# A value product issued one unit later, ahead of the next unit's third transposing round

### What does this kernel compute?

```python
def block(qi):
    s = jnp.einsum('bqhmd,bkhmd->bhmqk', qi.astype(F32), kf) * (DH ** -0.5)
    p = jax.nn.softmax(s, axis=-1)
    a = p[:, :, 0] - lam * p[:, :, 1]
    return jnp.einsum('bhqk,bkhe->bqhe', a, vf)
...
o = o * lax.rsqrt(jnp.mean(jnp.square(o), axis=-1, keepdims=True) + LN_EPS)
```

### Which lines change?

The product of unit i - 2 is issued in the pass that turns unit i - 1, between the scores of unit i + 1 and the third round. In the third round the wait is for the eviction of the first round alone, and the next user of bank 6 waits for both the third round's eviction and the product's. ScalarE evicts the product of unit i - 3 where it evicted that of unit i - 2, in one more pass.

```diff
@@ a_t, on TensorE
             for r, b, k0, n in rounds(kind)[some]:
-                take(b)
+                if r == 2:
+                    q.wait_ge("ATv", i, 0)
+                else:
+                    take(b)
...
                 mm.then_inc(*q.up("AT", i, r))
-                frees[b] = [("ATv", i, r)]
+                frees[b] = [("ATv", i, r)] + (frees[b] if r == 2 else [])
@@ the passes on TensorE
             if i + 1 < NU:
                 scores(i + 1, 1)
+            if 2 <= i <= NU + 1:
+                pv(i - 2)
             if 1 <= i <= NU:
                 a_t(i - 1, slice(2, 3))
-                pv(i - 1)
@@ the passes on ScalarE
-        for i in range(NU + 2):
+        for i in range(NU + 3):
             if i < NU:
                 exps(i, 0)
-            if i >= 2:
-                o_ev(i - 2)
+            if i >= 3:
+                o_ev(i - 3)
```

### What did one profiled run look like?

How to read it: one execution, slowest core, us unless ns; L and a number is a source line. 1 busy time by engine, 2 the same in 40 slices (tenths; PEclk the granted TensorE clock), 3 DMA queues, 4 the chain that set the end, 5 groups by cost and what they waited for, 6 DMA issues and landing times.

```text
span 1930.4 us, 26623 instructions; the slowest of 8 cores (1907.9 to 1930.4 us)
## 1 busy us (share of the span) xinstructions
PE 1446.0 (75%) x8800; PEld 768.2 (40%) x8800; DVE 1067.8 (55%) x1784; ACT 803.9 (42%) x1580; POOL 89.7 (5%) x127
## 2 busy tenths in 40 slices
PE   0059997886779657667667767694599999999896
PEld 0035543333434453344444444342344444444342
DVE  0668886994387333766767777388323321111187
ACT  0533433332323553687888888322433311111021
POOL 0000000000210011000000000000000000000000
PEclk9989999897989878887898898798799999999998
DMA  9271427437983458621222221136221102033333
GB/s 148 90 156 60 107 93 169 125 135 184 244 172 102 132 169 178 130 59 34 58 49 44 58 59 45 55 108 152 60 44 22 23 23 49 18 66 66 87 118 122
DMA packets 89446, 184.11 MB, mean 95 GB/s; under 512 B 22872, under 2 KB 51416, under 8 KB 82656
## 3 DMA queue, kind: packets, MB, share of 16 engines
q1 hardware_dynamic: 65744, 120.59, 19.6%
q0 software_dynamic: 23568, 61.82, 19.3%
HBM read 181.92 MB, written 59.10 MB: 125 GB/s over the span
## 4 chain that ended last, share of the span: by engine, by line
PE 45%; DVE 19%; ACT 12%; DMA 11%; issue 9%; SPq 4%; DVEq 0%; ACTq 0%; POOL 0%; POOLq 0%
PE m_ps L701 8%; ACT m_X L942 5%; PE m_ps L616 4%; PE m_ps L690 4%; PE m_ps L472 4%; DVE m_X L1229 3%; PE m_ps L653 3%; ACT m_Y L741 3%; PE m_ps L519 3%; PE m_ps L334 3%; DVE m_stats L1088 2%; DMA m_H<-lk 2%; DMA m_Y<-s_opW 2%; PE m_ps L460 2%; DMA m_Y<-s_opQ 2%
## 5 line engine op out<-in xcount | busy, mean ns | idle before, releaser
L741 ACT ACTIVATE m_Y<-m_ps 128x512 bf16<-128x512 f32 (+6 forms) x411 | 230.5, 588 | 207.2 <-PE m_ps L616 57.6
L1367 DVE TENSOR_REDUCE m_nmx<-m_ps 128x1 f32<-128x1280 f32 (+1 forms) x192 | 217.0, 1131 | 63.2 <-PE m_ps L519 45.3
L942 ACT ACTIVATE m_X<-m_ps,m_nmx 128x1280 bf16<-128x1280 f32 (+1 forms) x192 | 199.3, 1038 | 16.1 <-DVE m_rz L1374 12.0
L701 PE MATMUL m_ps<-m_X,m_wr 128*128 128x512 bf16 x768 | 175.2, 381 | 2.5 <-DMA m_X<-m_U 2.5
L1229 DVE TENSOR_TENSOR m_X<-m_Y 128x1024 f32<-128x1024 f32 x128 | 151.1, 1221 | 18.8 <-DMA s_opQ<-m_X 12.2
L519 PE MATMUL m_ps<-m_X 128*128 128x512 bf16 (+1 forms) x384 | 109.7, 402 | 63.7 <-ACT m_X L942 60.8
L1500 DVE SCALAR_TENSOR_TENSOR m_Y<-m_ps,m_bfno,m_X 128x512 bf16<-128x512 f32 x48 | 36.0, 750 | 216.5 <-PE m_ps L701 216.5
L741 ACT ACTIVATE m_X<-m_ps 128x128 f32<-128x128 f32 (+4 forms) x184 | 73.2, 408 | 158.3 <-PE m_ps L371 49.4
L535 PE MATMUL m_ps<-m_identb,m_X 128*128 128x128 bf16 x704 | 106.5, 233 | 20.1 <-ACT m_junk L961 13.0
L1037 ACT ACTIVATE m_X<-m_ps 128x512 f32<-128x512 f32 x48 | 28.7, 597 | 218.4 <-PE m_ps L690 218.4
L701 PEld LDWEIGHTS m_ps<-m_X,m_wr 128*128 128x128 bf16 x768 | 75.4, 98 | 94.6 <-issue 5.2
(11 more groups left out here) (189 smaller groups left out, 2340.4 us busy)
## 6 DMA issues: line engine op xcount, KB each, us to landing
m_wr<-wmod POOLq DMA_DIRECT2D x12, 1024.0 KB, 19.7
m_wr<-win_e POOLq DMA_DIRECT2D x12, 1024.0 KB, 15.8
m_X<-xin SPq DMA_DIRECT2D x24, 512.0 KB, 4.6
s_opW<-m_Y SPq DMA_DIRECT2D x16, 512.0 KB, 3.0
s_opQ<-m_X SPq DMA_DIRECT2D x32, 256.0 KB, 3.9
m_Y<-s_opW SPq DMA_DIRECT2D x16, 512.0 KB, 5.6
m_Y<-s_opQ SPq DMA_DIRECT2D x16, 512.0 KB
m_wr<-win_o POOLq DMA_DIRECT2D x8, 1024.0 KB, 12.4
```

The costliest lines, as they stand in the source:

```text
L701: mm = e.matmul(K.bank(b), lhsT=wf[:, kt, (ot % 2) * 128:(ot % 2 + 1) * 128], rhs=K.mixedT[:, kt, ts], start=(kt == 0), stop=(kt == 15))
L741: e.activation(out=out, in_=in_, func=AF.Copy, scale=scale).then_inc(*q.up(*label))
L942: e.activation(out=K.Pm[i % 2][m][:, 0:n], in_=K.bank(3 * m, 3)[:, 0:n], func=AF.Exp, bias=K.nmx[:, c:c + 1], scale=1.0, accum_out=K.Z[:, ...
L1367: e.reduce_max(out=K.nmx[:, c:c + 1], in_=K.bank(3 * m, 3)[:, 0:256 if kind else 1280], axis=AX.X, negate=True).then_inc(*q.up("nm", i, m))
```

### How long did it take before?

| | |
|---|---|
| median of 2 runs | 1936.24 us (1933.9 to 1938.57) |
| profiled execution | 1931.99 us, span 1930.4 us on its slowest core |
| TensorE busy | 1446.0 us (75% of the span) |
| VectorE busy | 1067.8 us (55%) |
| ScalarE busy | 803.9 us (42%) |
| ScalarE in slices 17 to 25, in tenths | 6 8 7 8 8 8 8 8 8 |
| granted TensorE clock in these slices, in tenths | 8 8 7 8 9 8 8 9 8 |

### What happened to the run time?

Slower: a run takes 2.3% more time than it did.

| | before | after |
|---|---|---|
| median time | 1936.92 us (10 runs) | 1981.23 us (11 runs) |
| ratio | | 1.0231, 95% interval 1.0201 to 1.026 |
| profiled execution | 1931.99 us | 1990.98 us |
| span of core 1 | 1930.4 us | 1970.1 us |
| granted clock of core 1, 800 to 1200 us | 0.88 | 0.80 |

A period is the time from one unit's first exponential to the next unit's, read off ScalarE's timeline; the last unit has none. Ratios leave out runs in which one die ran at a lower clock than the other; in the last experiment this leaves two runs against three of before. Core 1 was the slowest of the profiled execution before and core 7 after, so I compare core 1 with core 1: its span grew by 39.7 us, its attention by 471.2 - 428.9 = 42.3 us. The cost lies in the long units, and the short ones gave 7.7 us back.

What follows compares the result with a forecast made beforehand. A loop through ScalarE and TensorE was taken to bound the attention in long units; 64 x (0.75 x 0.55 + 0.25 x 1.07) = 43 us added, nothing saved or added elsewhere, gave 1978 us, range 1958 to 1996.

Steps and rivals of the forecast that it cites:

- The place on the loop: Long units: product put between scores and third round, where ScalarE already waits, so its whole issue time is added, about 0.55 us.
- 0.55 us per unit at full clock: Long units: added issue time of ten product matmuls, 0.72 us less the last result's latency; weighted 0.75 over 64 units.
- The removed wait of 47.1 us saves nothing: Product's wait for the third eviction, 47.1 us in all, lies off the loop, as the scores wait for the exponential anyway.
- TensorE's own stream: Rival: TensorE sets the pace, the 47.1 us are saved, about 1889 us; faster by over 2% had chance 0.03.
- A quarter of the long units at the lower clock, at 1.07 us each: Granted clock of 0.8 to 0.85 puts about a quarter of 64 long units there; ten matmuls add about 1.07 us.
- A clock granted higher because TensorE rests more: Smaller discount on the forecast sum: more rest on TensorE would bring a higher granted clock; no size given.
- Nothing for the short units: Short units keep their order through bank 6 (turning, its eviction, product, its eviction), so nothing was added for them.

Runs made afterwards that it cites:

- the last experiment: Changed kernel with 14 matmuls, whose result nobody reads, added behind the third round of each long unit: 1948.17 and 1952.43 us, against 1933.07, 1934.52 and 1937.58 us of before.

### Why was the prediction right, and where it was not?

The main cause of the 2.3% is that the value product of a long unit, ten matmuls, was moved from the shadow of an exponential to a place between the second scores and the third transposing round, where ScalarE already waited. The unit went from 4.79 to 5.35 us at full clock. With the product put back behind the third round, still one unit late, it took 4.80 us and the kernel 1.003 of the time before. The move costs in two ways of about the same size. On core 1 the long units together took 312.6 us before and 362.6 us after, and 337.3 us in a kernel with the changed order whose clock was kept up by idle matmuls: 24.7 us by the order itself, 25.3 us by the clock that fell with it (27.2 and 23.8 us in the mean of the eight cores; one profiled execution of each kernel). The short units gave 7.7 us back.

**The place on the loop.** The prediction said that the loop runs from the second exponential through the second scores, the third round and its eviction to the next exponential, that ScalarE rested only 0.19 us in it, and that the product's issue time is therefore added in full. That held: ScalarE's rest ahead of that eviction became 0.75 us, and with 2, 10 and 20 matmuls in the product the unit took 4.91, 5.35 and 5.91 us.

**0.55 us per unit at full clock.** The size held, 0.56 us, but not for all 64 long units. With the clock kept up the 40 steady units (the third to seventh of each head) took 21.7 us more than before and the eighth ones 5.2 us more, while the first two of each head took 2.2 us less: 24.7 us in place of some 35 us. The first two owe a part of their gain to that kernel's higher clock, so the order alone is rather more than 24.7 us, by at most these 2.2 us. The Trainium skill, TensorE: Matmul & The Clock Gate, section "Wait — 56ns, not 53.3ns?", gives 55.6 ns from one matmul of 128 columns to the next at full clock and 106.7 ns at half; the trace agrees, with 0.56 us for ten more matmuls when the product was issued twice, and matmuls of the changed kernel at 948.04, 948.15 and 948.26 us at the lower clock.

**The removed wait of 47.1 us saves nothing.** It held: the wait of the product shrank to 8.8 us on core 1, while the kernel got slower. With only 2 of 10 matmuls the old order kept its unit of 4.80 us, so TensorE's own stream does not set the pace.

**A quarter of the long units at the lower clock, at 1.07 us each.** This term was mis-sized, and its reason was wrong. It spread the lower clock of before evenly over the long units, took the same clock for after, and counted the product alone. Before, the lower clock of core 1 lay in the first two units of each head (66 of their 83 us) and in the short units (43 of 116 us), and hardly in the steady ones (2.5 of 192 us). Those first two units, a quarter of the long ones, paid little: 82.6 us before, 84.3 us after. The loss came from units that had been at full clock. None of the 40 steady units of a core took over 6 us before; after, 12 to 17 did, and most of these take 6.58 us, 1.79 us more than before, since scores and third round lie on the loop too. On core 1 the steady units went from 192.0 to 230.8 us, +38.8 us, of which 40 x 0.56 = 22.4 us is the order and 16.4 us the clock; with the clock kept up they took 213.7 us, which agrees. The other 24 long units added 131.7 - 120.6 = 11.1 us, 9.5 us of it the eighth unit of a head (37.9 to 47.4 us). With the clock kept up the 24 took 123.6 us, so 3.0 us of the 11.1 us is the order and 8.2 us the clock.

**"A clock granted higher because TensorE rests more"** was named as a discount, and it goes the other way. Over 800 to 1200 us core 1 was granted 0.88 before and 0.80 after. With 14 idle matmuls per long unit added in the rest of the changed kernel, off the loop, it was 0.92, no steady unit was slow, and the kernel was some 16 us above the kernel before run beside it, where the changed kernel is 44 us above. So up to 28 us hang on the clock. That is an upper bound for the clock's share in the loss, since 0.92 is also above the 0.88 of before; on core 1 it is 25.3 us in the long units and 108.6 - 104.7 = 3.9 us in the short ones.

**Nothing for the short units.** A miss: their periods fell from 116.3 to 108.6 us on core 1. The tenth unit of each head gained 9.9 us (32.6 to 22.6 us), next to the pass that in six of the eight heads also computes a modulation row on TensorE; the ninth and eleventh lost 2.6 and 2.0 us, the twelfth gained 2.4 us. With the late product behind the third round the tenth unit took 32.4 us, so the gain belongs to the product's place. That the row no longer stands behind the product's wait for its third eviction is my reading; no run separated it, and it is not all of the gain, as the two heads without such a row gave 1.8 us of the 9.9 us.

The mechanism of the order was right, but that the total came out so close, 43 us forecast and 44 us measured, is luck. Against the attention of core 1, which grew by 42.3 us, the sum holds 35 us for the order where 24.7 us was measured, 8 us for the lower clock where 25.3 us was measured, and nothing for the short units, which gave 7.7 us back.

### What carries over to other kernels?

Before moving work to take a wait away, ask what hides that work now. Here TensorE's wait of 47.1 us lay inside ScalarE's exponentials and cost nothing, and a place behind the scores, for which ScalarE was already waiting, cost the product's whole issue time. When TensorE is not the bottleneck, read its clock beside the loop: this change lost as much again by the clock as by the order, and the changed kernel with matmuls added in the rest was faster than without.

### What did the runs show of the hardware?

- Taking 8 of 10 product matmuls out of the shadow in the kernel before made it 0.6% slower (1.0041 to 1.0079). The clock of core 1 over 800 to 1200 us fell from 0.88 to 0.78, with 6 to 9 of 40 steady units slowed.
- Adding 14 matmuls per long unit to the changed kernel made it about 28 us faster (16 us above the kernel before instead of 44 us), at a clock of 0.92 instead of 0.80. In the records matmuls of 128 columns stand either 0.055 or 0.107 us apart, the levels of 2.4 and 1.2 GHz, and the level changes inside a unit. The Trainium skill, TensorE: Matmul & The Clock Gate, section "A second HAM failure mode: psum-queue depth-cycling", tells of short idles between groups of matmuls that make the clock swing between these levels; the trace agrees, with a rest of 1.93 us between the groups of matmuls and a clock that changes from one unit to the next.
- Within the changed kernel the slow steady units (third to seventh long unit of a head, over 6 us) all begin with the longer rest of TensorE. Over the eight cores 120 of the 220 steady units behind a rest of 1.9 us or more were slow, and none of the 100 behind a rest of 1.6 to 1.8 us, most of them shortened by four transposes of the finished head's output. With the product issued twice it was 179 of 236, and none of 84.
- Between kernels neither the share of rest nor the longest rest puts them in order. Per long unit without transposes, at full clock, TensorE rests 0.62 + 0.59 + 0.26 = 1.47 us of 4.79 us before (31%, no slow steady unit) and 1.93 + 0.26 = 2.19 us of 5.35 us after (41%, 12 to 17 of 40). With the product issued twice it is 2.19 us of 5.91 us (37%), and yet 20 to 24 units were slowed. With 2 of 10 matmuls in the old order the rests mostly measured 0.62 and 0.81 to 1.04 us and 6 to 9 units were slow, while with the idle matmuls an undivided rest of 1.15 us slowed none. What decides stays open.
